# Two output tiles by quarters in turn at the start of seven dense products

## The chip, the cores and the metric

The kernel runs on one core of a Trainium2 chip. The metric is device time in microseconds (us) of one execution, shown as the median of three runs.

## What is computed

The reference is a stack of three blocks over one sequence of 1024 positions with 1024 channels, in float32:

```python
x = first_block(...)    # S5 mixer layer, then a spatial-gating (SGU) layer
x = second_block(...)   # state-space (SSD) + retention mixer, then a gated MLP
return third_block(...) # mLSTM + wide convolution, merged, then a gated side input
```

What matters here are its dense products, each of 1024 positions by some 1024 input channels. Seven of them take as operand something that is normalised, gated or mixed right before:

```python
h = rmsnorm(x, norm_g[0]);  proj = h @ s5_w_in            # first half: s5_branch
y = gelu(s5_mixer(...));    y * sigmoid(y @ s5_w_glu + b) # s5_glu
x = x + (sgu_mixer(u, v) * silu(gate)) @ sgu_w_out        # sgu_out
h = rmsnorm_2(x, norm1_w);  proj = h @ w_in               # its part for the convolution: xbc
x = x + concat([y_ssd, y_ret]) @ w_out                    # the y_ret half: out_ret
yb = (silu(c) * silu(zb)) @ w_pw2 + b_pw2                 # yb
x = x + merged @ w_out                                    # out3
```

## The kernel before, in words

Everything is held with channels on the 128 partitions. A dense product makes output tiles of 128 channels by 1024 positions, eight or more of them per product. A tile adds up eight operand tiles k = 0 to 7 (128 input channels each). To keep float32 precision on TensorE, operand and weight are both split in a high and a low part: for each k the tile takes high weight times high operand, high times low, and low times high, each in two halves of 512 positions, which is six matmuls per k and 48 per output tile (`pe_tile`, L437, matmul at L456).

Output tiles are numbered through the whole program, and even and odd ones take turns in two places: two PSUM buffers (`proj_ps`), two buffers of raw weights, two of high and two of low weights. Four counters link the engines:

- `w_split`: the weights of a tile are split. In most products GpSimd does it (`split_tile`, L416: high part at L423, then low part at L426). It starts on the weights of a tile when the tile two before it is finished (L421), because that one used the same buffers. In the first S5 product ScalarE makes the high part (`weight_hi`, L402, at L407) behind its own eviction of that earlier tile, and VectorE the low part (`weight_lo`, L409, at L413).
- `psum_free`: tiles are taken out of PSUM, in order. A tile starts when the tile two before it was taken out (L448). Who takes it out differs: ScalarE (`store_tile`, L484), or VectorE (`scale_tile`, L497; `add_tile`, L541; in `merge_dve`, L1775).
- `h_ready`: operand tiles are split. ScalarE makes the high part (`split_hi`, L598), VectorE the low part (`split_lo`, L605), one k after the other; TensorE waits for each k (L451).
- `proj_done`: output tiles are finished.

The waits for weights and PSUM stand at the first k of a tile:

```python
            if first == 0:
                pe.wait_ge(psum_free, tile + (2 if alone else 1))
                pe.wait_ge(w_split, tile + 3)
            for k in range(first, end):
                pe.wait_ge(h_ready, hb + k + 1)
```

Each engine runs its own list in the order written. TensorE takes the output tiles of a product one after the other (`project_pe`, L464, a loop over pairs). `pe_tile` can also run a quarter of a tile (`part`, two of the eight k); the kernel does that already in places, for example the first two tiles of `down0`, which run by halves in turn.

Three more places touch the argument. In the xbc product a small product (`spread_pe`, L712, at L715) stands between the first and the second tile; VectorE copies its result at L794 and then works on the finished tiles. In `sgu_dve` (L933) VectorE first makes operand tiles 0 to 4 of sgu_out (`gated`, L955) and only then takes the last tile of the product before, sgu_gate, out of PSUM (L497). In `merge_dve` (L1764) VectorE makes the low parts of operand tiles 0 to 6 of out3 before it takes the last tile of yb out (L1775); in `convb_act` (L1675) ScalarE makes seven high parts for yb before it stores the last tile of ya (L484).

Of the kernel before, what the change touches and what calls it, by code (L numbers as in the profile page):

```python
# [120 lines left out]
S5_LEAD = 6  # L121
S5_BESIDE = ((("s5_branch", 6),), (("s5_branch", 7), ("s5_gate", 0)), *[(("s5_gate", m),) for m in range(1, 7)])
S5_TILES = [("s5_branch", m) for m in range(S5_LEAD)] + [x for step in S5_BESIDE for x in step] + [("s5_gate", 7)]
# [149 lines left out]
def build(nc, t, out, scratch, blocks=(1, 2, 3)):  # L273

    plan = Plan(blocks)
    with ExitStack() as ctx:
        sems = {}

        def S(name):

            if name not in sems:
                sems[name] = ctx.enter_context(nc.semaphore(name))
            return sems[name]
# [74 lines left out]
        def pairs(e, n):  # L358

            if n == 1:  # L360
                yield 0, range(1)
            else:
                with e.Fori(0, n // 2) as i:
                    yield i, range(2)
# [4 lines left out]
        def place(name, i, s):  # L369

            if isinstance(i, int):
                n = plan.at[name][2 * i + s]
                return n, n // 2, n % 2
            n = plan.p[name]["t0"] + s
            return i * 2 + n, i + n // 2, n % 2
# [58 lines left out]
        def tile_ps(name, i, s, alone):  # L434
            return PP[1] if alone else PP[place(name, i, s)[2]]

        def pe_tile(pe, name, i, s, alone=False, part=None):  # L437
            p = plan.p[name]
            kt, t0 = p["kt"], p["t0"]
            first, end = (0, kt) if part is None else (2 * part, 2 * part + 2)  # L440
            hi, lo = (AUhi, AUlo) if p["src"] in ("au0", "au2") else (Hhi, Hlo)
            hb = plan.hb[p["src"]][0]
            tile, _, slot = place(name, i, s)
            ps = tile_ps(name, i, s, alone)
            at = KT - 2 if p["src"] == "p" else 0
# [6 lines that stand above are left out]
                if k == kt - 1 and s == 0 and p["after_other"]:  # L452
                    pe.wait_ge(psum_free, t0 + 2)
                for n, (a, b) in enumerate(((whi, hi), (whi, lo), (wlo, hi))):
                    for h in range(2):
                        mm = nc.tensor.matmul(ps[:, h * HALF:(h + 1) * HALF], a[slot][:, k, :],  # L456
                                              b[:, at + k, h * HALF:(h + 1) * HALF],
                                              start=(k == 0 and n == 0), stop=(k == kt - 1 and n == 2))
                if k < kt - 1 and isinstance(i, int) and LAST_READER.get(name) == 2 * i + s:
                    mm.then_inc(S("h_freed"), 1)  # L460
            if end == kt:
                mm.then_inc(proj_done, 1)

        def project_pe(pe, name, first=0):  # L464
            n = plan.p[name]["n"]
            tail = 2 if name in LAST_READER else 0
            for i, steps in pairs(pe, n - first - tail):
                for s in steps:
                    pe_tile(pe, name, i, s + first)
            for s in range(tail):  # L470
                pe_tile(pe, name, n // 2 - 1, s)

        def store_tile(act, name, i, s, func, bias=None, subchunks=False, alone=False):

            tile = place(name, i, s)[0]
            turn, u = stage_place(name, i, s)
            act.wait_ge(proj_done, tile + 3)
            act.wait_ge(stored[u], turn * 16 + 16)
            dst, src = st[u][:, :], tile_ps(name, i, s, alone)[:, :]
            if subchunks:  # L480
                dst = dst.rearrange("p (s c) -> p c s", s=SUB)
                src = src.rearrange("p (c s) -> p c s", s=SUB)
            if bias is None:
                a = nc.scalar.activation(dst, src, func)  # L484
            else:
                a = nc.scalar.activation(dst, src, func, bias=PC[:, ds(i * 2 + s, 1), ROW[bias]])
            a.then_inc(psum_free, 1)
            act.wait_ge(psum_free, tile + 3)
            act.dma_start(scratch[name][ds(i * (2 * P) + s * P, P), :], st[u][:, :]).then_inc(stored[u], 16)
# [176 lines left out]
        def norm_full_pe(pe, name):  # L666
            b = plan.nb[name]
            for k in range(KT):
                pe.wait_ge(S("sq_ready"), b["sq_ready"] + k + 1)
                for h in range(2):  # L670
                    mm = nc.tensor.matmul(PS[:, h * HALF:(h + 1) * HALF], ones[:, :],
                                          nsq[k % 2][:, h * HALF:(h + 1) * HALF], start=(k == 0), stop=(k == KT - 1))
                mm.then_inc(S("sq_summed"), 1)
# [356 lines left out]
        def prologue_pe(pe):  # L1030
            pe.wait_ge(S("consts_set"), 1)
# [2235 lines left out]
        @block.sync  # L3267
        def _(sp):
            s5_prep_sync(sp)
            prologue_sync(sp)  # L3270

            s5_sync(sp)
            s5_glu_sync(sp)
            project_load(sp, "s5_glu", first=2)
            for n in ("s5_out", "sgu_v"):
                project_load(sp, n)
            sgu_sync(sp)
            project_load(sp, "sgu_out", first=2)

            for n in ("xbc", "dt"):  # L3280
                project_load(sp, n)
            ssd_prep_sync(sp)
            project_load(sp, "z")
            ssd_sync(sp)
            ret_sync(sp)
            for s in range(2):
                load_tile(sp, "out_ret", 0, s)
            sp.wait_ge(S("mx_stored"), 32 * NCH)
            operand_load(sp, "ret", rt_in, ks=range(OB))
            operand_load(sp, "ret", rt_in, gate="g", gates=ros, ks=range(OB, KT))  # L3290
            project_load(sp, "out_ret", first=2)
            mlp_sync(sp)
            p_sync(sp)

            block3_sync(sp)
            convb_sync(sp)
            project_load(sp, "out3")
            ple_sync(sp)
            project_load(sp, "ple_gate")
            epilogue_sync(sp)  # L3300
# [17 lines left out]
        @block.tensor  # L3318
        def _(pe):
            pe.sem_inc(proj_done, 2)  # L3320
            prologue_pe(pe)

            norm_full_pe(pe, "norm_g0")
            for name, m in S5_TILES[0:S5_LEAD]:
                pe_tile(pe, name, m // 2, m % 2)
            s5_pe(pe)
            project_pe(pe, "s5_glu")
            project_pe(pe, "s5_out")
            norm_deferred_pe(pe, "norm_g1", "sgu_v")
            project_pe(pe, "sgu_v", first=2)  # L3330
            sgu_pe(pe)
            project_pe(pe, "sgu_out")

            norm_merged_pe(pe, "norm1")
            pe_tile(pe, "xbc", 0, 0)
            spread_pe(pe, plan.nb["norm1"], 1, nrs, 0)
            pe_tile(pe, "xbc", 0, 1)
            project_pe(pe, "xbc", first=2)
            project_pe(pe, "dt")
            ssd_prep_pe(pe)  # L3340
            ssd_pe(pe)
            ret_pe(pe)
            project_pe(pe, "out_ret")
            mlp_pe(pe)
            for first in (0, 2):
                for m in range(2):
                    for part in (first, first + 1):
                        pe_tile(pe, "down0", 0, m, part=part)
            project_pe(pe, "down0", first=2)
            project_pe(pe, "down1")  # L3350
            project_pe(pe, "down2")

            norm_merged_pe(pe, "norm_g3", beside="ple")
            mlstm_prep_pe(pe)
            project_pe(pe, "za")
            mlstm_pe(pe)
            convb_pe(pe)
            project_pe(pe, "yb")
            project_pe(pe, "out3")
            norm_deferred_pe(pe, "ple_g", "ple_gate")  # L3360
            for m in range(2, last_k):
                pe_tile(pe, "ple_gate", m // 2, m % 2)
            last_tile_pe(pe, "final3")
# [99 lines left out]
```

## Time and profile before

| | |
|---|---|
| median of three runs | 3751.06 us (3749.05 to 3752.11) |
| profiled execution, its own time | 3755.77 us |
| its span of instructions | 3754.0 us |
| TensorE busy | 3556.3 us (95%) |
| VectorE, ScalarE, GpSimd busy | 2323.0, 1058.2, 800.3 us (62%, 28%, 21%) |
| TensorE's mean granted clock | 0.975 of full speed |

The profile was taken of one execution. PE is TensorE, DVE VectorE, ACT ScalarE, POOL GpSimd. A row of a timeline begins with the start in the span and how long the instructions took; in brackets at its end stands how long the engine was idle before, and what ended that. Positions in the span serve as names of places below: 42 is the start of s5_branch, 383 of s5_glu, 857 of sgu_out, 976 of xbc, 1747 of out_ret, 3456 of yb and 3547 of out3.

### The profile page before, as it was taken

Reading aid. Unit: us, or ns where it says so; the run is one execution under the profiler, and the core shown is the slowest. Engines: PE = TensorE matmul, PEld = TensorE weight load, DVE = VectorE, ACT = ScalarE, POOL = GpSimd, SP = SyncE. Lnnn points to the kernel's source line nnn. Section 1 sums busy time; section 2 is a strip of 40 time slices with the busy share of each in tenths; the row PEclk is TensorE's granted clock in tenths of the full one; section 3 lists DMA queues with packets and bytes.
Section 4 is the critical chain, followed back from the end, with each engine's and each line's share of the span. In section 5 each row is a group of like instructions: output and inputs, shape, how many; then the busy total and the mean of one; then the engine's idle time right before and its main releaser. Section 6 shows DMA issues by size and latency. Waiting matters only on the chain. (4 is left out here: it accounts for less than half of the span.)

```text
span 3754.0 us, 43805 instructions
## 1 busy us (share of the span) xinstructions
PE 3556.3 (95%) x16966; PEld 2908.2 (77%) x16966; DVE 2323.0 (62%) x2502; ACT 1058.2 (28%) x1266; POOL 800.3 (21%) x365
## 2 busy tenths in 40 slices
PE   6798999999899999998899999999999999999998
PEld 4687788887687787876788887887778788877786
DVE  7687452166670664455776665446469888877646
ACT  3355221121103332221333332113332122224222
POOL 0000534333233322232100001434100000014432
PEclk9899999999999999999999999999999999999998
DMA  3234313252115666553132234214433555554421
GB/s 129 68 86 124 108 50 111 98 161 84 34 51 164 162 162 157 152 134 134 51 85 78 75 85 150 83 46 133 152 126 127 167 163 163 152 192 165 159 95 62
DMA packets 546375, 438.93 MB, mean 117 GB/s; under 512 B 34184, under 2 KB 497416, under 8 KB 546208
## 3 DMA queue, kind: packets, MB, share of 16 engines
q1 hardware_dynamic: 481488, 305.47, 29.3%
q10 hardware_dynamic: 64720, 131.19, 9.5%
q8 instruction: 110, 1.80, 0.2%
q14 instruction: 57, 0.47, 0.0%
HBM read 302.54 MB, written 131.69 MB: 116 GB/s over the span
## 5 line engine op out<-in xcount | busy, mean ns | idle before, releaser
L456 PE MATMUL proj_ps<-Hhi,w_hi 128*128 128x512 f32 x3552 | 1143.5, 403 | 108.6 <-DVE Hlo L605 56.1
L456 PE MATMUL proj_ps<-Hlo,w_hi 128*128 128x512 f32 x3552 | 1107.4, 393 | 0.0
L456 PE MATMUL proj_ps<-Hhi,w_lo 128*128 128x512 f32 x3552 | 1103.4, 392 | 0.0
L423 POOL TENSOR_TENSOR w_hi<-w_raw,zero_col 128x1024 fp32r<-128x1024 f32 (+2 forms) x179 | 341.6, 1908 | 2885.6 <-PE proj_ps L456 2449.8
L456 PEld LDWEIGHTS proj_ps<-Hhi,w_hi 128*128 128x128 f32 x3552 | 661.4, 190 | 282.0 <-issue 70.2
L456 PEld LDWEIGHTS proj_ps<-Hlo,w_hi 128*128 128x128 f32 x3552 | 674.6, 190 | 144.7
L456 PEld LDWEIGHTS proj_ps<-Hhi,w_lo 128*128 128x128 f32 x3552 | 672.9, 189 | 144.8
L426 POOL TENSOR_TENSOR w_lo<-w_raw,w_hi 128x1024 fp32r<-128x1024 f32 (+2 forms) x179 | 456.5, 2550 | 25.5
L1112 DVE SCALAR_TENSOR_TENSOR WORK<-WORK,param_cols 128x1024 f32<-128x1024 f32 x240 | 311.8, 1299 | 19.8 <-issue 0.4
L484 ACT ACTIVATE stage<-proj_ps 128x1024 f32<-128x1024 f32 x112 | 130.3, 1163 | 578.5 <-PE proj_ps L456 577.5
L541 DVE TENSOR_TENSOR XT<-XT,proj_ps 128x1024 f32<-128x1024 f32 x64 | 78.1, 1220 | 255.2 <-PE proj_ps L456 255.2
L700 ACT ACTIVATE AUX<-XT 128x1024 f32<-128x1024 f32 (+1 forms) x47 | 49.9, 1061 | 319.2 <-DVE XT L541 293.6
L497 DVE TENSOR_TENSOR stage<-proj_ps,AUX 128x1024 f32<-128x1024 f32 x24 | 29.4, 1225 | 134.4 <-PE proj_ps L456 132.3
L605 DVE TENSOR_TENSOR Hlo<-WORK,Hhi 128x1024 fp32r<-128x1024 f32 x56 | 84.1, 1535 | 22.6 <-ACT Hhi L598 19.5
L413 DVE TENSOR_TENSOR w_lo<-w_raw,w_hi 128x1024 fp32r<-128x1024 f32 x64 | 78.1, 1222 | 20.1 <-ACT w_hi L407 16.7
L551 DVE TENSOR_TENSOR AUX<-AUX 128x1024 f32<-128x1024 f32 x31 | 74.9, 2415 | 25.0 <-ACT AUX L700 23.7
L505 ACT ACTIVATE stage<-stage 128x1024 f32<-128x1024 f32 x24 | 25.4, 1060 | 191.1 <-DVE stage L497 191.1
L598 ACT ACTIVATE Hhi<-WORK 128x1024 fp32r<-128x1024 f32 x56 | 58.1, 1056 | 74.8 <-DVE WORK L632 22.9
L407 ACT ACTIVATE w_hi<-w_raw 128x1024 fp32r<-128x1024 f32 x64 | 67.7, 1060 | 27.0 <-ACT stage L484 24.1
L456 PE MATMUL proj_ps<-AUhi,w_hi 128*128 128x512 f32 x224 | 69.5, 391 | 1.2 <-issue 1.0
L1966 DVE SCALAR_TENSOR_TENSOR WORK<-WORK,param_cols 128x1024 f32<-128x1024 f32 x36 | 68.0, 1888 | 2.7
L456 PE MATMUL proj_ps<-AUlo,w_hi 128*128 128x512 f32 x224 | 69.6, 392 | 0.0
(545 smaller groups left out, 4730.8 us busy)
## 6 DMA issues: line engine op xcount, KB each, us to landing
w_raw<-in_w_in SPq DMA_DIRECT2D x101, 512.0 KB, 4.5
w_raw<-in_sgu_w_in SPq DMA_DIRECT2D x24, 512.0 KB, 3.9
w_raw<-in_w_out SPq DMA_DIRECT2D x24, 512.0 KB, 4.0
mid_au<-AUX ACTq DMA_DIRECT2D x22, 512.0 KB, 3.2
w_raw<-in_s_w_in SPq DMA_DIRECT2D x16, 512.0 KB, 4.4
WORK<-mid_acs SPq DMA_DIRECT2D x8, 1024.0 KB, 17.1
mid_qkv<-stage ACTq DMA_DIRECT2D x16, 512.0 KB, 5.0
WORK<-mid_qkv SPq DMA_DIRECT2D x16, 512.0 KB, 6.2
```

Source lines behind the costliest of these rows:

```text
L407: nc.scalar.activation(whi[slot][:, :, :], raw[slot][:, :, :], ACT.Copy).then_inc(S("w_hi_ready"), 1)
L413: engine.tensor_tensor(wlo[slot][:, :, :], raw[slot][:, :, :], whi[slot][:, :, :].bitcast(F32), ALU.subtract)\
L423: nc.gpsimd.tensor_tensor(whi[slot][:, 0:kt, :], w, zero_col[:, 0:1].unsqueeze(2).to_broadcast([P, kt, P]), ALU.add)
L426: nc.gpsimd.tensor_tensor(wlo[slot][:, 0:kt, :], raw[slot][:, 0:kt, :], whi[slot][:, 0:kt, :].bitcast(F32), ALU.subtract).then_inc(w_split, 1)
L456: mm = nc.tensor.matmul(ps[:, h * HALF:(h + 1) * HALF], a[slot][:, k, :], b[:, at + k, h * HALF:(h + 1) * HALF], start=(k == 0 and n == 0) ...
L484: a = nc.scalar.activation(dst, src, func)
L541: nc.vector.tensor_tensor(x, x, o.unsqueeze(1), ALU.add).then_inc(psum_free, 1)
L551: nc.vector.tensor_tensor(nsq[0], nsq[0], nsq[1], ALU.add).then_inc(S("sq_added"), 1)
L598: nc.scalar.activation(Hhi[:, k, :], src, ACT.Copy, scale=scale).then_inc(hhi_ready, 1)
L605: m = nc.vector.tensor_tensor(dst, src, part.bitcast(F32), ALU.subtract)
L1112: m = nc.vector.scalar_tensor_tensor(out=acc, in0=u[:, j:j + SEQ], scalar=col(f"convb_w{j}", k), in1=acc, op0=ALU.mult, op1=ALU.add)
L1966: nc.vector.scalar_tensor_tensor(out=acc, in0=u, scalar=xbcol(f"w{j}", k), in1=acc, op0=ALU.mult, op1=ALU.add)
```

## The change

The first two output tiles of seven products run by quarters in turn: the first tile takes operand tiles 0 and 1, then the second tile takes the same two, then the first takes 2 and 3, and so on. In xbc the small product that stood between the two tiles follows them. Nothing else moves: the lists of the other engines, the loads and all the waits stay as they are.

```diff
+        def first_two_pe(pe, name):
+            for part in range(4):
+                for s in range(2):
+                    pe_tile(pe, name, 0, s, part=part)
...
             norm_full_pe(pe, "norm_g0")
-            for name, m in S5_TILES[0:S5_LEAD]:
+            first_two_pe(pe, "s5_branch")
+            for name, m in S5_TILES[2:S5_LEAD]:
                 pe_tile(pe, name, m // 2, m % 2)
             s5_pe(pe)
-            project_pe(pe, "s5_glu")
+            first_two_pe(pe, "s5_glu")
+            project_pe(pe, "s5_glu", first=2)
...
             sgu_pe(pe)
-            project_pe(pe, "sgu_out")
+            first_two_pe(pe, "sgu_out")
+            project_pe(pe, "sgu_out", first=2)
 
             norm_merged_pe(pe, "norm1")
-            pe_tile(pe, "xbc", 0, 0)
+            first_two_pe(pe, "xbc")
             spread_pe(pe, plan.nb["norm1"], 1, nrs, 0)
-            pe_tile(pe, "xbc", 0, 1)
             project_pe(pe, "xbc", first=2)
...
             ret_pe(pe)
-            project_pe(pe, "out_ret")
+            first_two_pe(pe, "out_ret")
+            project_pe(pe, "out_ret", first=2)
...
             convb_pe(pe)
-            project_pe(pe, "yb")
-            project_pe(pe, "out3")
+            first_two_pe(pe, "yb")
+            project_pe(pe, "yb", first=2)
+            first_two_pe(pe, "out3")
+            project_pe(pe, "out3", first=2)
             norm_deferred_pe(pe, "ple_g", "ple_gate")
```

Two places show it in the lists themselves. First TensorE's list at the start of sgu_out, in the kernel before: the last low-weight matmuls of the product ahead (`proj_ps1`, the odd PSUM buffer), the loop's entry, and the first tile (`proj_ps0`) with its first and second operand tile.

```order
L456 MATMUL proj_ps1<-Hhi,w_lo1 128x512 x2
L363 UNCONDITIONAL_BRANCH
L363 ISA
L449 REGISTER_ALU [waits psum_free]
L456 MATMUL proj_ps0<-Hhi,w_hi0 128x512 [waits h_ready,w_split]
L456 MATMUL proj_ps0<-Hhi,w_hi0 128x512
L456 MATMUL proj_ps0<-Hlo,w_hi0 128x512 x2
L456 MATMUL proj_ps0<-Hhi,w_lo0 128x512 x2
L456 MATMUL proj_ps0<-Hhi,w_hi0 128x512 [waits h_ready]
```

The same place with the change, from the first tile's second operand tile on:

```order
L456 MATMUL proj_ps0<-Hhi,w_hi0 128x512 [waits h_ready]
L456 MATMUL proj_ps0<-Hhi,w_hi0 128x512
L456 MATMUL proj_ps0<-Hlo,w_hi0 128x512 x2
L456 MATMUL proj_ps0<-Hhi,w_lo0 128x512 x2
L456 MATMUL proj_ps1<-Hhi,w_hi1 128x512 [waits h_ready,w_split,psum_free]
L456 MATMUL proj_ps1<-Hhi,w_hi1 128x512
L456 MATMUL proj_ps1<-Hlo,w_hi1 128x512 x2
L456 MATMUL proj_ps1<-Hhi,w_lo1 128x512 x2
L456 MATMUL proj_ps1<-Hhi,w_hi1 128x512 [waits h_ready]
```

After two operand tiles of the first tile the second tile begins, with its waits for weights and for PSUM; before, six more operand tiles of the first tile stood ahead of them.

Second, TensorE's list in xbc before, at the end of the first tile: its last operand tile, the small product (`mix_ps`), and the second tile's beginning.

```order
L456 MATMUL proj_ps0<-Hhi,w_hi0 128x512 [waits h_ready]
L456 MATMUL proj_ps0<-Hhi,w_hi0 128x512
L456 MATMUL proj_ps0<-Hlo,w_hi0 128x512 x2
L456 MATMUL proj_ps0<-Hhi,w_lo0 128x512 x2
L715 MATMUL mix_ps<-AUX,ones 128x512 [waits rstd_ready]
L715 MATMUL mix_ps<-AUX,ones 128x512
L456 MATMUL proj_ps1<-Hhi,w_hi1 128x512 [waits h_ready,w_split,psum_free]
```

And with the change, at the end of both tiles (line numbers are five higher there): the second tile's last operand tile, the small product, and the loop with the third tile.

```order
L456 MATMUL proj_ps1<-Hhi,w_hi1 128x512 [waits h_ready]
L456 MATMUL proj_ps1<-Hhi,w_hi1 128x512
L456 MATMUL proj_ps1<-Hlo,w_hi1 128x512 x2
L456 MATMUL proj_ps1<-Hhi,w_lo1 128x512 x2
L720 MATMUL mix_ps<-AUX,ones 128x512 [waits rstd_ready]
L720 MATMUL mix_ps<-AUX,ones 128x512
L363 UNCONDITIONAL_BRANCH
L363 ISA
L449 REGISTER_ALU [waits psum_free]
L456 MATMUL proj_ps0<-Hhi,w_hi0 128x512 [waits h_ready,w_split]
```

The small product now stands between the second and the third tile. The end of the first tile, which starts the split of the third tile's weights, stands two operand tiles ahead of the end of the second.

## Rows read from the trace of the kernel before

**Rows 1.** The page's head and its busy times: us, share of the span, instructions.

```profile
span 3754.0 us, 43805 instructions
PE 3556.3 (95%) x16966; PEld 2908.2 (77%) x16966; DVE 2323.0 (62%) x2502; ACT 1058.2 (28%) x1266; POOL 800.3 (21%) x365
```

**Rows 2.** Waits of PE: who for whom, us in total, times, longest.

```profile
PE proj_ps L456 <- DVE Hlo L605: 56.1, 26, 14.1
```

**Rows 3.** Windows, two tiles each: length, busy PE PEld DVE ACT POOL, clock, DMA.

```profile
42.32:71.04 28.72, 25.56 (x96) 19.46 (x97) 26.45 (x62) 11.15 (x11) 0.00 (x0) 0.91 0.07 24
383.07:407.68 24.61, 24.61 (x96) 20.09 (x97) 7.88 (x5) 3.46 (x3) 11.48 (x4) 0.88 0.69 235
857.28:889.17 31.89, 25.45 (x98) 19.78 (x96) 22.71 (x22) 7.71 (x8) 8.54 (x4) 0.89 0.39 125
976.03:1006.48 30.45, 26.71 (x100) 19.54 (x101) 25.78 (x23) 7.37 (x7) 4.30 (x2) 0.94 0.06 18
1747.04:1777.45 30.41, 25.14 (x97) 18.97 (x97) 22.87 (x18) 8.13 (x8) 4.55 (x2) 0.94 0.56 190
3456.33:3481.58 25.25, 22.43 (x96) 17.94 (x97) 16.58 (x11) 11.55 (x12) 9.10 (x4) 1.00 0.58 204
3546.86:3573.30 26.44, 23.67 (x97) 19.07 (x96) 16.54 (x10) 2.12 (x2) 10.36 (x4) 0.94 0.14 40
```

**Rows 4.** Timeline of POOL in out_ret: start, us, instruction, idle before and its end.

```profile
1766.81 1.89 POOL L423 TENSOR_TENSOR w_hi<-w_raw,zero_col 128x1024 fp32r<-128x1024 f32 x1 [22.14 <-PE proj_ps L456]
1768.85 2.66 POOL L426 TENSOR_TENSOR w_lo<-w_raw,w_hi 128x1024 fp32r<-128x1024 f32 x1
1777.69 1.89 POOL L423 TENSOR_TENSOR w_hi<-w_raw,zero_col 128x1024 fp32r<-128x1024 f32 x1 [6.18 <-PE proj_ps L456]
```

**Rows 5.** Timeline of DVE at the end of xbc's operand.

```profile
989.71 2.54 DVE L605 TENSOR_TENSOR Hlo<-AUX,Hhi 128x1024 fp32r<-128x1024 f32 x2
```

**Rows 6.** Timeline of POOL in xbc.

```profile
994.08 1.89 POOL L423 TENSOR_TENSOR w_hi<-w_raw,zero_col 128x1024 fp32r<-128x1024 f32 x1 [35.01 <-PE proj_ps L456]
996.11 2.41 POOL L426 TENSOR_TENSOR w_lo<-w_raw,w_hi 128x1024 fp32r<-128x1024 f32 x1
```

**Rows 7.** Timeline of ACT, then of DVE, in s5_branch.

```profile
60.36 2.06 ACT L484 ACTIVATE stage<-proj_ps 128x1024 f32<-128x1024 f32 x1 [1.44 <-PE proj_ps L456]
...
62.90 1.06 ACT L407 ACTIVATE w_hi<-w_raw 128x1024 fp32r<-128x1024 f32 x1 [0.47 <-ACT stage L484]
...
67.66 1.22 DVE L413 TENSOR_TENSOR w_lo<-w_raw,w_hi 128x1024 fp32r<-128x1024 f32 x1
```

**Rows 8.** Timeline of POOL in s5_glu.

```profile
385.99 3.17 POOL L426 TENSOR_TENSOR w_lo<-w_raw,w_hi 128x1024 fp32r<-128x1024 f32 x1
...
409.96 3.19 POOL L426 TENSOR_TENSOR w_lo<-w_raw,w_hi 128x1024 fp32r<-128x1024 f32 x1
```

**Rows 9.** Timeline of DVE, then of POOL, in sgu_out.

```profile
867.82 1.22 DVE L497 TENSOR_TENSOR stage<-proj_ps,AUX 128x1024 f32<-128x1024 f32 x1
...
891.45 2.39 POOL L426 TENSOR_TENSOR w_lo<-w_raw,w_hi 128x1024 fp32r<-128x1024 f32 x1
```

**Rows 10.** Timeline of ACT, then of POOL, in yb.

```profile
3460.52 1.00 ACT L484 ACTIVATE stage<-proj_ps 128x1024 f32<-128x1024 f32 x1
...
3483.86 3.20 POOL L426 TENSOR_TENSOR w_lo<-w_raw,w_hi 128x1024 fp32r<-128x1024 f32 x1
```

**Rows 11.** Timeline of DVE, then of POOL, in out3.

```profile
3554.33 1.27 DVE L1775 SCALAR_TENSOR_TENSOR WORK<-proj_ps,param_cols,WORK 128x1024 f32<-128x1024 f32 x1
...
3563.89 2.39 POOL L426 TENSOR_TENSOR w_lo<-w_raw,w_hi 128x1024 fp32r<-128x1024 f32 x1
```

**Rows 12.** Timeline of PE at idle stretches elsewhere in the program.

```profile
200.92 1.39 PE L3183 MATMUL proj_ps<-WORK 128*128 128x128 f32 x6 [2.32 <-DMA WORK<-mid_s_branch]
...
284.95 2.02 PE L3183 MATMUL proj_ps<-WORK 128*128 128x128 f32 x16 [2.54 <-DMA WORK<-mid_s_branch]
```

**Rows 13.** Windows right behind these: columns as in the windows above.

```profile
201.20:204.60 3.40, 3.40 (x18) 3.40 (x17) 2.59 (x5) 1.98 (x7) 0.00 (x0) 0.50 0.65 103
...
286.50:289.90 3.40, 2.25 (x21) 2.06 (x19) 3.07 (x6) 1.37 (x5) 0.00 (x0) 1.00 0.50 101
```

## The prediction

> **What bounds the kernel now.** I read the page first: TensorE is busy 95% of the span [rows 1], so only its idle time and its half-speed stretches can be won. The list of waits says who causes the idle time in dense products: mostly the low part of an operand tile, 56.1 us in 26 places [rows 2]; that is what this change can reach. Then I took one window per product, from the start of its first tile to the end of its second [rows 3]. The reader should see three numbers in each: the length, TensorE's busy time (the rest is idle), and the granted clock. A tile behind the start takes 10.88 us: GpSimd starts on the next weights when a tile ends, and two such starts stand at 1766.81 and 1777.69 [rows 4]. Two tiles so take 21.76 us at full clock, a quarter of a tile 2.72, one operand tile of one output tile 1.36. The clock adds its part: 1.2 instead of 2.4 GHz doubles a stretch, so a window with clock c loses (1 - c) times its length. In out_ret that is 0.06 x 30.41 = 1.8 us.
>
> **What the quarters give, and what they cost.** While an operand arrives slowly, TensorE has two pieces of work per operand tile instead of one. If nothing else is late, the two tiles then end 21.76 us plus the loss by the clock after their start; I use this bound wherever the last operand tile is there before the last two quarters (in xbc it is there at 992.25 [rows 5]). Against this stand two waits. First, **the third tile's weights**. Their split starts when the first tile ends. Before, a whole second tile (10.88 us) covered it; now only one quarter, 2.72 us. A split takes 1.89 + 2.66 us and ends 4.70 us after its start with the pause between [rows 4]; with 2.41 it is 4.44 [rows 6], with 3.19 or 3.20 (VectorE at work beside it) some 5.2 [rows 8, 10]. It starts 0.24 us behind the tile's end (1777.69 against the 1777.45 where the window closes [rows 3, 4]). So TensorE stands still for 2.0 us (4.44 + 0.24 - 2.72), 2.2 us, or 2.75 us. Second, **the second tile's PSUM**: it begins after one quarter instead of four, and whatever took the previous product's last tile out of PSUM late now stops TensorE, with the quarters queued behind it.
>
> The seven products, each up to the start of its third tile:
>
> - s5_branch: 42.32 + 21.76 + 0.09 x 28.72 = 66.7 instead of 71.04. But the third tile's weights come from ScalarE and VectorE. The first tile ends at 63.95; eviction from 64.15 for 2.06, a pause of 0.48, high part 1.06, low part 1.22 [rows 7], so 69.0 (VectorE itself gets there at 67.66, as before). Gain **2.0**, with a stall of 2.3. What follows starts when TensorE gets there and shifts along.
> - s5_glu: nothing to win, TensorE has no idle time in its window. The second tile's weights are ready at 385.99 + 3.17 = 389.16 [rows 8]; a first quarter at half clock takes 5.4 and ends at 388.5, so 0.7 us of waiting, then the third tile's split of 5.2 us: loss 0.7 + 2.75, **3.5** in all.
> - sgu_out: the first quarter ends at 860.0. The second tile needs VectorE's L497, which ends at 869.04 [rows 9]. Before, TensorE used 864 to 869 for the first tile. After: 869.1 + seven quarters (19.04) + a restart at half clock. That restart costs some 2 us (1.8 in out_ret, 2.6 in s5_branch, 2.9 in s5_glu [rows 3]; I take 2.2, the bounds 0 and 3): 890.3 against 889.17, then a stall of 2.0 (2.39 [rows 9]). Loss **3.1**.
> - xbc: 976.03 + 21.76 + 1.8 = 999.6. The small product that moved behind both tiles takes at most 1.8 (the first tile ends 0.24 before GpSimd's start at 994.08 [rows 6]; from there to the window's end are 12.64, a tile is 10.88), to 1001.4, and covers most of the split, which ends at 996.9 + 0.24 + 4.44 = 1001.6. Before 1006.48: gain **4.9**. VectorE's copy and the work on tiles behind it start some 5 us later, but ScalarE empties PSUM, and VectorE is off the path; if that cover were gone, the 5 us would come back.
> - out_ret: 1747.04 + 21.76 + 1.8 = 1770.6, then 2.2 of stall: 1772.9 against 1777.45. Gain **4.5**.
> - yb: the second tile waits for ScalarE's eviction, which ends at 3461.52 [rows 10]; seven quarters from there, 3480.6, then 2.75 of stall, against 3481.58. Loss **1.8**.
> - out3: TensorE's idle time of 2.8 us lies late: it runs seven operand tiles and then waits for the last one, which ScalarE and VectorE make behind L1775. Now it runs a quarter, to 3549.6, and waits for L1775, which ends at 3555.60 [rows 11]. 3555.65 + 19.04 + 2.1 for the restart = 3576.8 against 3573.30, then 2.0 (2.39 [rows 11]). Loss **5.5**.
>
> The sum without the clock at the stalls: -2.0 + 3.5 + 3.1 - 4.9 - 4.5 + 1.8 + 5.5 = **+2.5 us**. The number of matmuls does not change, and no DMA is moved; loads of weights hang on the splits, as before.
>
> **The clock at the stalls.** Six stalls of 2.0 to 2.75 us are new (in xbc the small product leaves 0.2). What a stall of that size does to the clock, the trace shows both ways: behind an idle time of 2.32 us at 200.92 the clock is 0.50 for 3.4 us, behind one of 2.54 at 284.95 it is 1.00 [rows 12, 13]. A half-speed stretch of 3.4 us costs 1.7. I take four of six falling: 6.8 us; the bounds are 0 and 10.2. The Trainium skill, "TensorE: Matmul & The Clock Gate", section "Why this matters for your kernels", warns only of idle gaps longer than these; by it the clock would fall behind none of the six and the sum would stay at +2.5. The row at 200.92 differs from it, so the measurement decides here.
>
> Together 2.5 + 6.8 = +9.3 us. Made against the profiled execution (3755.77, its span 3754.0, about 1.8 around it) that is 3765.1; that execution lies 4.7 above the median of the runs shown, 3751.06, so the prediction is 3751.06 + 9.3 = **3760.4**.
>
> **Rivals.**
>
> - *The stalls come, the clock stays.* For it: the row at 284.95, stalls barely as long as it. Time: 3751.06 + 2.5 = 3753.6, no change.
> - *The third tile is not late, faster.* If the third tile's weights were there when the second tile ends, all these stalls fall away: s5_branch -4.3, s5_glu +0.7, sgu_out +1.1, xbc -5.1, out_ret -6.8, yb -1.0, out3 +3.5, together -11.9: 3739.2. It decides at a split of 2.5 us or less after the first tile's end (2.72 - 0.24). Against it: the shortest split in these rows is 4.44, and its start is tied to the first tile's end by L421.
> - *Gains are swallowed, losses stay.* If the 4.9 in xbc and the 4.5 in out_ret meet a later wait on VectorE or a DMA that does not move, they are lost: 3760.4 + 9.4 = 3769.8. For it: VectorE starts its work in xbc 5 us later. Against: behind both products TensorE again works through tiles for a hundred us and more, and VectorE is busy only 62% of the span.
> - *The change does nothing*, since operands are not late: excluded by the idle time in [rows 3] (5.3 us in out_ret).
>
> **How the numbers follow.** 0.2% of the time (7.5 us) is about what a measurement of this kernel tells from no change. Forecast 0.60, clock stays 0.24, faster 0.08, swallowed gains 0.08. The forecast's own range is 3755 to 3764 (two to six falls, and 2 us for the restarts); some 0.7 of it lies beyond 7.5 us, the rest within. So slower 0.42 + 0.08 = 0.50, within 0.42 (0.18 + 0.24), faster 0.08. For eight in ten the range takes in the case without the clock, and leaves out the faster case and the far end of the last: 3750 to 3767.
>
> **What would show it.** In the profile of the changed kernel TensorE should be idle 2.0 to 2.8 us before the third tile of s5_branch, s5_glu, sgu_out, out_ret, yb and out3, with GpSimd's low part as releaser (VectorE's L413 line in s5_branch), and new idle times of about 9 us before 869 in sgu_out, 6 us before 3556 in out3 and 1 us in yb and s5_glu, all before the second tile's first quarter. The idle time between operand tiles in xbc and out_ret should be gone, and their third tiles should start about 4.9 and 4.5 us earlier measured from their first. The clock's rows should show half speed behind about four of the stalls. The prediction is wrong if TensorE goes from the second tile to the third without idle time, if the second tile of sgu_out or out3 starts before L497 or L1775 ends, or if the time is below 3744.

## The result and the profile after

The changed kernel takes 3760.9 us (median of 11 runs, 3755.0 to 3768.1), the kernel before 3751.06 us. The ratio is 1.0023 with a 95% interval of [1.0014, 1.0032], so +5 to +12 us: **slower by a quarter of a per cent**. Predicted was 3760.4 us. All numbers of lines in after.py behind L471 are 5 higher (L610 is L605 of before).

First the page, its head and TensorE's busy time, of the changed kernel:

```profile
span 3753.3 us, 43775 instructions
...
PE 3548.9 (95%) x16966; PEld 2903.6 (77%) x16966; DVE 2333.9 (62%) x2502; ACT 1058.0 (28%) x1266; POOL 817.3 (22%) x365
```

A trap lies here. Against [rows 1] the span is 0.7 us *shorter*, in a kernel whose median is 9.8 us longer. The parts tell it: TensorE's idle time, span less busy, rose from 3754.0 - 3556.3 = 197.7 to 3753.3 - 3548.9 = 204.4 us, and the same 16966 matmuls were busy 7.4 us less, at a mean granted clock of 0.976 instead of 0.975. This one execution took 3755.0 us, the fastest of the 11; the one shown of before lies 4.7 us above its median. Idle time is no firm measure either: a second profile of the old order (the control below) has 3754.8 - 3552.3 = 202.5 us of it. So spans of single profiles are not compared here, but stretches, and for these too one profile is good to a few us only.

The windows from the first tile's start to the third's, after the change (length, busy time of PE, PEld, DVE, ACT, POOL, granted clock, DMA share, GB/s), answer to [rows 3]:

```profile
42.14:68.83 26.69, 24.45 (x96) 19.67 (x97) 24.64 (x51) 12.50 (x12) 0.00 (x0) 0.90 0.05 21
381.62:409.63 28.01, 23.95 (x96) 19.05 (x96) 7.89 (x5) 4.58 (x4) 10.97 (x5) 0.93 0.57 195
857.57:891.91 34.34, 23.18 (x91) 18.36 (x91) 22.50 (x20) 7.42 (x7) 9.14 (x5) 0.85 0.29 95
978.90:1004.45 25.55, 25.46 (x100) 19.86 (x100) 17.06 (x16) 8.43 (x8) 4.30 (x3) 0.93 0.00 1
1743.70:1769.37 25.67, 23.61 (x97) 19.07 (x97) 21.13 (x17) 8.16 (x8) 4.56 (x3) 0.93 0.59 204
3446.99:3474.16 27.17, 22.62 (x96) 17.76 (x97) 18.10 (x11) 11.55 (x12) 9.88 (x5) 1.00 0.49 167
3541.16:3572.38 31.22, 23.56 (x97) 18.73 (x96) 15.40 (x10) 2.12 (x2) 10.31 (x5) 0.95 0.06 17
```

Lengths, before and after, beside the terms of the prediction:

| product | before | after | change | predicted |
|---|---|---|---|---|
| s5_branch | 28.72 | 26.69 | -2.0 | -2.0 |
| s5_glu | 24.61 | 28.01 | +3.4 | +3.5 |
| sgu_out | 31.89 | 34.34 | +2.5 | +3.1 |
| xbc | 30.45 | 25.55 | -4.9 | -4.9 |
| out_ret | 30.41 | 25.67 | -4.7 | -4.5 |
| yb | 25.25 | 27.17 | +1.9 | +1.8 |
| out3 | 26.44 | 31.22 | +4.8 | +5.5 |
| sum | | | +0.9 | +2.5 |

A second profile of the changed kernel, described further down, has windows of 26.68, 28.04, 35.69, 26.35, 26.33, 27.16 and 31.61 us: -2.0, +3.4, +3.8, -4.1, -4.1, +1.9 and +5.2, a sum of +4.1 against the same profile of before.

TensorE's list of waits shows what changed places. Columns: waiting tile and line, who released it, us in total, times, longest:

```profile
PE proj_ps L456 <- DVE Hlo L610: 33.0, 7, 14.1
PE proj_ps L456 <- issue: 26.4, 6, 11.3
...
PE proj_ps L456 <- POOL w_lo L426: 10.8, 5, 2.6
PE proj_ps L456 <- DVE stage L502: 9.4, 1, 9.4
...
PE proj_ps L456 <- DVE WORK L1780: 5.9, 1, 5.9
```

The wait for operand tiles fell from 56.1 us in 26 places [rows 2] to 33.0 in 7. Of these 23 us, some 14 lie in s5_branch, xbc, out_ret and yb, where the quarters do what they are for; the other 9 lie in sgu_out and out3, where TensorE now stands in another wait meanwhile. New are five waits for the third tile's low part (10.8 us, none over 2.6; the sixth, 2.25 us in s5_branch, is under "issue", and so is one of 1.5 us for the second tile's weights in s5_glu) and two waits for PSUM, 9.4 us in sgu_out and 5.9 in out3.

One stall step by step, in out_ret. The timeline of GpSimd, then of TensorE (start, us, instruction, idle before and its end):

```profile
1764.67 1.89 POOL L423 TENSOR_TENSOR w_hi<-w_raw,zero_col 128x1024 fp32r<-128x1024 f32 x1 [23.33 <-PE proj_ps L456]
1766.71 2.61 POOL L426 TENSOR_TENSOR w_lo<-w_raw,w_hi 128x1024 fp32r<-128x1024 f32 x1
...
1769.37 0.73 PE L456 MATMUL proj_ps<-Hhi,w_hi 128*128 128x512 f32 x2 [2.06 <-POOL w_lo L426]
```

The first tile's end lets GpSimd start at 1764.67; it is done at 1769.32, TensorE goes on at 1769.37. The second tile had ended 2.06 us earlier.

### The profile page after: what moved, and what is told of

It is laid out like the page before. It is cut to its first block, busy times and chain, and to the rows that moved or that the text cites. A ratio compares the mean times of both kernels' runs of the same rounds, so it can differ in the third digit from the quotient of the medians.

```text
span 3753.3 us, 43775 instructions
## 1 busy us (share of the span) xinstructions
PE 3548.9 (95%) x16966; PEld 2903.6 (77%) x16966; DVE 2333.9 (62%) x2502; ACT 1058.0 (28%) x1266; POOL 817.3 (22%) x365
## 4 chain that ended last, share of the span: by engine, by line
PE 40%; issue 5%; DVE 2%; POOLq 1%; ACT 1%; DMA 1%; DVEq 0%; SPq 0%; POOL 0%; ACTq 0%
PE proj_ps L456 26%; PE proj_ps L2683 6%; PE mix_ps L2683 5%; POOLq L425 1%; PE mix_ps L1476 1%; DMA w_raw<-in_w_proj_a 0%; PE proj_ps L1490 0%; ACT stage L489 0%; PE proj_ps L1341 0%; PE mix_ps L1335 0%; PE proj_ps L1335 0%; PE mix_ps L1464 0%; PE mix_ps L1474 0%; DVE WORK L1117 0%; POOL w_lo L426 0%
## 5 line engine op out<-in xcount | busy, mean ns | idle before, releaser
L456 PE MATMUL proj_ps<-Hhi,w_hi 128*128 128x512 f32 x3552 | 1141.2, 403 | 116.3 <-DVE Hlo L610 33.0
L456 PE MATMUL proj_ps<-Hlo,w_hi 128*128 128x512 f32 x3552 | 1106.9, 393 | 0.0
L456 PE MATMUL proj_ps<-Hhi,w_lo 128*128 128x512 f32 x3552 | 1104.2, 392 | 0.0
L423 POOL TENSOR_TENSOR w_hi<-w_raw,zero_col 128x1024 fp32r<-128x1024 f32 (+2 forms) x179 | 354.3, 1979 | 2869.4 <-PE proj_ps L456 2443.4
L456 PEld LDWEIGHTS proj_ps<-Hhi,w_hi 128*128 128x128 f32 x3552 | 661.4, 190 | 287.9 <-issue 81.6
L456 PEld LDWEIGHTS proj_ps<-Hlo,w_hi 128*128 128x128 f32 x3552 | 673.9, 190 | 144.3
L456 PEld LDWEIGHTS proj_ps<-Hhi,w_lo 128*128 128x128 f32 x3552 | 673.3, 190 | 144.9
L1117 DVE SCALAR_TENSOR_TENSOR WORK<-WORK,param_cols 128x1024 f32<-128x1024 f32 x240 | 311.7, 1299 | 19.8 <-issue 0.4
L502 DVE TENSOR_TENSOR stage<-proj_ps,AUX 128x1024 f32<-128x1024 f32 x24 | 29.4, 1224 | 134.4 <-PE proj_ps L456 132.3
L610 DVE TENSOR_TENSOR Hlo<-WORK,Hhi 128x1024 fp32r<-128x1024 f32 x56 | 86.2, 1572 | 22.2 <-ACT Hhi L603 18.6
L510 ACT ACTIVATE stage<-stage 128x1024 f32<-128x1024 f32 x24 | 25.4, 1060 | 189.6 <-DVE stage L502 189.6
L456 PE MATMUL proj_ps<-AUhi,w_hi 128*128 128x512 f32 x224 | 69.5, 391 | 1.2 <-issue 1.0
L456 PE MATMUL proj_ps<-AUlo,w_hi 128*128 128x512 f32 x224 | 69.6, 392 | 0.0
L456 PE MATMUL proj_ps<-AUhi,w_lo 128*128 128x512 f32 x224 | 69.5, 392 | 0.0
```

The costliest lines, as they stand in the source:

```text
L423: nc.gpsimd.tensor_tensor(whi[slot][:, 0:kt, :], w, zero_col[:, 0:1].unsqueeze(2).to_broadcast([P, kt, P]), ALU.add)
L610: m = nc.vector.tensor_tensor(dst, src, part.bitcast(F32), ALU.subtract)
L1117: m = nc.vector.scalar_tensor_tensor(out=acc, in0=u[:, j:j + SEQ], scalar=col(f"convb_w{j}", k), in1=acc, op0=ALU.mult, op1=ALU.add)
```

## Experiments

The order of the first two tiles is written as a string: "0" is the next quarter of the first tile, "1" the next quarter of the second. The change is 01010101. Times stand against runs of the kernel before that were made beside them. The code shown is cut down, "..." marking a gap, and stands against the changed kernel where nothing else is said.

**The old order again, as control.**

```diff
-            first_two_pe(pe, "out_ret")
-            project_pe(pe, "out_ret", first=2)
+            project_pe(pe, "out_ret")
...
```

(the same for the other six products)

> All seven products in the old order: the kernel before, run beside the others for its granted clock. Theory (the third-tile stalls cost time directly and also through the clock): time within 0.1% of 3751 us, and the mean granted clock of its runs above the 0.9738 of the changed kernel's eleven runs by about 0.002, which is the 7 to 9 us that the measured +9.8 us hold beyond the waits. Rival (all of the +9.8 is idle time, the clock is the same): mean granted clock 0.9738, and the changed kernel's waits sum to +9.8 instead of the +1 that its profile shows.

Measured: 3755.43 us against 3753.81, ratio 1.000 [0.999, 1.001]. The mean granted clock of its 11 runs is 0.9758, of the changed kernel's 0.9738: 0.002 of 3755 us are 7.5 us (a mean over the span, idle time included, so rather too much). That agrees with the theory and not with its rival, an equal clock. A second profile of the same order also says how firm one window is. In its windows of out_ret and out3

```profile
1746.07:1780.26 34.19, 27.44 (x97) 20.54 (x98) 22.87 (x18) 8.13 (x8) 4.56 (x2) 0.86 0.49 169
...
3550.81:3575.64 24.83, 22.06 (x98) 17.94 (x96) 16.51 (x10) 2.12 (x2) 10.36 (x4) 1.00 0.14 42
```

out_ret takes 3.8 us more than in [rows 3] (TensorE waits 3.0 us for one of its operand tiles, and the clock was 0.86), out3 1.6 less (clock 1.00). A term read from one profile can be off by that much where a transfer or the clock has a part in it; xbc and yb came out at 30.49 and 25.26, as before.

**The three products that gain, alone.**

```diff
-            first_two_pe(pe, "s5_glu")
-            project_pe(pe, "s5_glu", first=2)
+            project_pe(pe, "s5_glu")
...
```

(the same for sgu_out, yb and out3)

> Quarters only in s5_branch, xbc and out_ret. Theory: third tiles of these earlier by 2.0, 4.8 and 4.7 us as in the changed kernel, two stalls of 2.0 to 2.3 us with half a chance each of 1.7 us at half clock: 3751 - 11.5 + 1.7 = 3741 us, range 3738 to 3744. Rival (gains of these products are swallowed by later waits): 3749 to 3753 us, with new idle time of TensorE on VectorE or a DMA behind them.

Measured: 3744.17 us against 3753.81, -9.6; ratio 0.9971 [0.9959, 0.9983]. Forecast was -10. The gains reach the end; they are not swallowed.

**The four products that lose, alone.** The mirror image:

```diff
-            first_two_pe(pe, "out_ret")
-            project_pe(pe, "out_ret", first=2)
+            project_pe(pe, "out_ret")
...
```

(the same for s5_branch and xbc)

> Quarters only in s5_glu, sgu_out, yb and out3. Theory: third tiles later by 3.4, 2.5, 1.9 and 4.8 us, and four stalls of 1.8 to 2.6 us with half a chance each of 1.7 us at half clock: 3751 + 12.6 + 3.4 = 3767 us, range 3764 to 3771. Rival (the clock does not care about the stalls): 3763 to 3764 us. Rival (losses are made up by later slack): under 3758 us.

Measured: 3772.39 us against 3753.81, +18.6; ratio 1.0045 [1.0031, 1.0059], so +12 to +22; forecast was +16, with a range of 13 to 20. Nothing is made up by later slack. The two halves add up: -9.6 + 18.6 = +9.0, beside the +9.8 of the whole change.

**The first tile ends earlier.** Nothing is taken out, but two quarters instead of one lie between the ends of the two tiles.

```diff
-            for part in range(4):
-                for s in range(2):
-                    pe_tile(pe, name, 0, s, part=part)
+            part = [0, 0]
+            for c in "01010011":
+                pe_tile(pe, name, 0, int(c), part=part[int(c)])
+                part[int(c)] += 1
```

> All seven products by quarters, but the first tile ends two quarters (5.44 us) before the second, in the order 0 1 0 1 0 0 1 1. Theory: the split of 4.4 to 5.2 us is covered, so the six stalls of 1.8 to 2.6 us before the third tiles are gone, and the waits of the second tiles for their PSUM (some 9.4 us in sgu_out, 5.9 in out3) stay. Against the changed kernel -2.3, -2.6, -1.8, -0.3, -1.3 (0.8 us of waiting for the last operand tile of out_ret), -2.6, -1.8 = -12.6 us and the clock that hung on the stalls: 3739 to 3743 us. Rival (the clock's loss is not tied to the stalls): -12.6 alone, 3748 us. Rival (the stalls are no cost, the second tiles' waits are all of it): 3757 us or more.

Measured: 3746.35 us against 3753.81, -7.5; ratio 0.998 [0.9971, 0.9989]; against the change's +9.8 that is 17 us. The gain over the kernel before is a little less than the 8 to 12 us that the expectation comes to. The timeline of GpSimd in out_ret:

```profile
1755.99 1.89 POOL L423 TENSOR_TENSOR w_hi<-w_raw,zero_col 128x1024 fp32r<-128x1024 f32 x1 [21.62 <-PE proj_ps L456]
1758.03 2.67 POOL L426 TENSOR_TENSOR w_lo<-w_raw,w_hi 128x1024 fp32r<-128x1024 f32 x1
1761.44 2.08 POOL L423 TENSOR_TENSOR w_hi<-w_raw,zero_col 128x1024 fp32r<-128x1024 f32 x1 [0.75 <-PE proj_ps L456]
```

The split ends at 1760.70, the second tile at 1761.2 (GpSimd's next start, 1761.44, stands some 0.24 behind a tile's end). The split is covered, and TensorE's waits for GpSimd's low part are gone from its list. The waits for PSUM are not (rows of the same list; line numbers behind the helper are 2 higher here):

```profile
PE proj_ps L456 <- DVE stage L504: 7.7, 1, 7.7
...
PE proj_ps L456 <- DVE WORK L1782: 5.9, 1, 5.9
```

One stall did not go, as expected of all six: in s5_branch TensorE still stood for 2.6 us; an experiment further down takes it up.

**The second tile waits its turn.** The change, but TensorE has quarters of the first tile to do until the second's PSUM is free.

```diff
-            first_two_pe(pe, "sgu_out")
+            first_two_pe(pe, "sgu_out", "00110011")
...
-            first_two_pe(pe, "out3")
+            first_two_pe(pe, "out3", "00011011")
```

> The changed kernel, but in sgu_out the order 0 0 1 1 0 0 1 1 and in out3 the order 0 0 0 1 1 0 1 1, so that TensorE has first-tile quarters to do until the second tile's PSUM is free. Theory (the second tile's PSUM wait is the loss there): the waits of 9.4 and 5.9 us fall to under 2 us, third tiles 5 us (sgu_out) and 9 us (out3) sooner after the start than in the changed kernel, no stall before them; about 14 us less waiting than the changed kernel, near 3746 us against 3754 us for the kernel before. Rival (the operand's last tile, not PSUM, holds these products): less than 4 us from the changed kernel, near 3759 us.

Measured: 3742.1 us against 3750.47, -8.4; ratio 0.9981 [0.9971, 0.9991]. In the list of waits the 9.4 us on VectorE's L502 are gone, and out3's 5.9 are

```profile
PE proj_ps L456 <- DVE WORK L1782: 0.5, 1, 0.5
```

So the PSUM waits were real losses, together with the two stalls that the same orders cover: 18 us against the change for two strings. How much of it belongs to each of the two, this run does not separate.

**Each product its own order.**

```diff
-            first_two_pe(pe, "s5_glu")
-            project_pe(pe, "s5_glu", first=2)
+            project_pe(pe, "s5_glu")
...
-            first_two_pe(pe, "yb")
+            first_two_pe(pe, "yb", "01010011")
```

(so for s5_branch, xbc and out_ret too; sgu_out and out3 as in the last one)

> Each product its own order: s5_glu as before; s5_branch, xbc, out_ret and yb 0 1 0 1 0 0 1 1; sgu_out 0 0 1 1 0 0 1 1; out3 0 0 0 1 1 0 1 1. Theory (no term is left but the gains): third tiles against the kernel before -2.0 (VectorE's part of s5_branch's third weights holds it), 0, -2.7, -4.8, -6.1, -0.7, -4.4 = -20.7 us, and one or two half-clock stretches fewer: 3731 us against 3754 us, range 3727 to 3737. Rival (what the operands no longer hold up, other waits take back): 3740 us or more, with longer waits on VectorE or DMA in the scans that follow.

Measured: **3730.13 us against 3750.47**, ratio 0.9951 [0.9935, 0.9967]: faster than both kernels. Its windows, in the same sequence of products without s5_glu (for sgu_out, out_ret and out3 up to the second tile's end, where the third's weights are ready):

```profile
42.13:68.79 26.66, 24.50 (x96) 19.70 (x97) 24.60 (x51) 13.13 (x12) 0.00 (x0) 0.90 0.05 21
851.36:880.52 29.16, 24.35 (x98) 19.13 (x96) 23.79 (x22) 8.49 (x8) 9.44 (x4) 0.88 0.38 126
967.37:992.94 25.57, 25.57 (x100) 20.41 (x101) 17.01 (x15) 8.38 (x8) 5.35 (x3) 0.90 0.03 7
1729.95:1755.46 25.51, 24.25 (x97) 19.18 (x98) 21.65 (x17) 8.15 (x8) 4.55 (x2) 0.93 0.61 206
3438.28:3462.91 24.63, 22.61 (x96) 17.75 (x96) 15.12 (x10) 11.30 (x12) 10.05 (x4) 1.00 0.49 171
3528.35:3550.91 22.56, 22.09 (x98) 17.96 (x97) 16.24 (x10) 2.12 (x2) 10.37 (x4) 1.00 0.09 24
```

Against [rows 3]: -2.1, -2.7, -4.9, -4.9, -0.6 and -3.9, together -19.1 of the measured -20.3.

**The stall that stayed, in s5_branch.** The kernel of the last experiment, with VectorE's low part of the third tile's weights (`weight_lo(dve, nc.vector, 2)`) moved ahead in `s5_prep_dve`:

```diff
+            weight_lo(dve, nc.vector, 2)
             ts(x, Lr(1), -1.0, None, ALU.add)
...
             ts(sp_F2, sp_F2, nsg, None, ALU.mult)
-            weight_lo(dve, nc.vector, 2)
```

> As e4_order_per_product, and VectorE makes the low part of s5_branch's third weights ahead of the last third of the S5 preparation. Theory (VectorE's place in its program, not the split's length, leaves the stall of 2.6 us in s5_branch): the stall is gone, third tile 2.5 us earlier, 2 to 4 us less than e4_order_per_product. Rival (ScalarE's high part or the eviction holds it): stall stays over 2 us, same time.

Measured: 3731.35 us against 3750.47, ratio 0.9953 [0.9938, 0.9968]: no gain. The stall did leave the third tile, but it stands before the fourth, where VectorE makes the next low part after the rest of its preparation (TensorE, then VectorE):

```profile
80.16 0.47 PE L456 MATMUL proj_ps<-Hhi,w_hi 128*128 128x512 f32 x1 [2.77 <-ACT stage L491]
...
78.84 1.22 DVE L413 TENSOR_TENSOR w_lo<-w_raw,w_hi 128x1024 fp32r<-128x1024 f32 x1
```

The row names ScalarE's L491, but that was done at 79.35 (77.42 + 1.93), the low part at 80.06: VectorE released it. Behind this stall the clock is 0.79 in the 8 us of the profile; behind the one before the third tile, in the last experiment, it was 1.00. The theory was right on who holds the tile and wrong on what that is worth.

**The change once more, and with a shorter cover.** The first is the changed kernel without an edit. The second lets the last quarters take turns by single operand tiles, so that 1.36 instead of 2.72 us lie between the two tiles' ends (`only=k` makes `pe_tile` run one operand tile; the lines for that are left out):

```diff
-            for part in range(4):
+            for part in range(3):
                 for s in range(2):
                     pe_tile(pe, name, 0, s, part=part)
+            for k in (6, 7):
+                for s in range(2):
+                    pe_tile(pe, name, 0, s, only=k)
```

> The changed kernel itself, on the chip of e8 and with a second profile of its clock. Theory (a stall of 1.8 to 2.6 us costs its length and, in more than half of the cases, 1.7 us at half clock behind it): time 8 to 11 us above the kernel before, idle time of TensorE 195 to 200 us, half clock behind three to five of the six stalls, not the same ones as in the first profile. Rival (the clock falls by the place, not by chance of the moment): the same three, in s5_glu, yb and out3.

> The changed kernel, but the last quarters alternate by single operand tiles, so that one operand tile (1.36 us) instead of a quarter (2.72 us) lies between the first tile's end and the second's. Theory: each stall before a third tile grows by 1.36 us, to 3.2 to 3.9 us, in xbc from 0.1 to 1.5; together +9.5 us of waiting, and one to three more stalls with half clock behind: 10 to 15 us above e7. Rival (something else than the first tile's end starts the split): stalls unchanged and within 3 us of e7. Rival (the clock adds nothing): 8 us or less above e7.

Measured: the change again 3760.86 us against 3751.09 (ratio 1.0027 [1.0016, 1.0039]), the shorter cover 3779.45 (1.0075 [1.0061, 1.0088]), 18.6 above it, more than the 10 to 15 expected. In the list of waits of the shorter cover (L458 is L456 of the change)

```profile
PE proj_ps L458 <- POOL w_lo L426: 19.1, 6, 4.0
```

the stalls grew from 10.8 us in five to 19.1 in six; the sixth is one of 1.4 us in xbc, and the other five grew by 1.4 each: as long as the theory says. The run of the change itself missed one part of its expectation: TensorE's idle time is 203.9 us in its profile, not 195 to 200. What the stalls do to the clock stands in the 8 us behind each. In the old order TensorE goes on without a stall at these places, and in both profiles of it the clock is 1.00 in the same row of all seven products; two of them:

```profile
407.68:415.68 8.00, 8.00 (x37) 6.63 (x36) 5.11 (x2) 1.12 (x1) 5.09 (x2) 1.00 0.23 61
...
3481.58:3489.58 8.00, 8.00 (x37) 6.63 (x36) 4.15 (x3) 2.01 (x2) 5.09 (x2) 1.00 0.70 270
```

Then the change in its first profile (s5_branch, s5_glu, sgu_out, out_ret, yb, out3):

```profile
68.83:76.83 8.00, 8.00 (x35) 6.63 (x36) 6.60 (x41) 1.56 (x2) 0.00 (x0) 1.00 0.42 132
409.63:417.63 8.00, 8.00 (x29) 6.54 (x30) 7.04 (x3) 0.00 (x0) 5.98 (x2) 0.82 0.27 79
891.91:899.91 8.00, 8.00 (x35) 6.64 (x36) 6.71 (x5) 1.06 (x1) 5.98 (x2) 1.00 0.27 77
1769.37:1777.37 8.00, 8.00 (x35) 6.65 (x36) 7.68 (x6) 1.79 (x2) 5.45 (x2) 1.00 0.34 95
3474.16:3482.16 8.00, 8.00 (x28) 6.51 (x29) 5.00 (x4) 2.01 (x2) 5.99 (x2) 0.79 0.94 327
3572.38:3580.38 8.00, 8.00 (x28) 6.43 (x29) 5.27 (x3) 1.06 (x1) 5.17 (x2) 0.79 0.35 101
```

Then the same places of the same program in its second profile:

```profile
68.55:76.55 8.00, 8.00 (x35) 6.63 (x36) 6.60 (x41) 1.48 (x2) 0.00 (x0) 1.00 0.42 132
407.89:415.89 8.00, 8.00 (x28) 6.42 (x29) 7.02 (x3) 0.00 (x0) 5.96 (x2) 0.79 0.28 83
891.82:899.82 8.00, 8.00 (x28) 6.48 (x29) 6.71 (x5) 1.06 (x1) 5.97 (x2) 0.79 0.28 83
1776.57:1784.57 8.00, 8.00 (x28) 6.43 (x29) 7.68 (x6) 1.79 (x2) 5.45 (x2) 0.79 0.34 97
3483.09:3491.09 8.00, 8.00 (x28) 6.44 (x29) 4.29 (x4) 2.01 (x2) 5.97 (x2) 0.79 0.85 273
3581.72:3589.72 8.00, 8.00 (x28) 6.42 (x29) 5.26 (x3) 1.06 (x1) 5.16 (x2) 0.79 0.39 112
```

Three falls, then five: 8 of 12. A row at 0.79 has lost 0.21 x 8 = 1.7 us, so 4.8 us in the first profile and 8.4 in the second.

The rival, that the clock falls by the place (s5_glu, yb and out3), does not hold: sgu_out and out_ret fell too, and in the run of the four losing products the clock stayed up in s5_glu and out3, while it fell behind sgu_out and yb:

```profile
410.19:418.19 8.00, 8.00 (x35) 6.64 (x36) 7.03 (x3) 0.00 (x0) 5.98 (x2) 1.00 0.30 80
...
3591.50:3599.50 8.00, 8.00 (x35) 6.60 (x36) 5.27 (x3) 1.06 (x1) 5.17 (x2) 1.00 0.38 104
```

The profiles of the other orders hold the same stalls as far as they keep them, and fewer falls: 2 of 4 in this one, 0 of 2 with the three gainers, 1 of 4 where the second tile waits its turn, 0 of 1 in each of the two orders that keep the stall of s5_branch alone. Over all seven profiles that is 11 of 24. The place is not without weight: none of the six in s5_branch fell, 11 of the 18 elsewhere did.

With the shorter cover all six rows show a fall, as these two do:

```profile
413.93:421.93 8.00, 8.00 (x24) 6.40 (x25) 7.02 (x3) 0.00 (x0) 5.97 (x2) 0.67 0.28 81
...
900.22:908.22 8.00, 8.00 (x28) 6.43 (x29) 6.70 (x5) 1.07 (x1) 5.99 (x2) 0.79 0.27 80
```

The half-clock stretch can be longer there too: 0.33 x 8 = 2.6 us behind s5_glu's stall of 4.0. Between the two profiles TensorE's idle time grew from 203.9 to 214.8 us, 10.9 where 9.5 was forecast, and the six rows lose 11.8 us instead of 8.4. Together that is less than 18.6; the profiled executions lie only 15.6 us apart, and why the medians differ by more than forecast is not settled.

## Why the prediction was right

- **The third tile's weights.** Right. Their split starts at the first tile's end, and one quarter covers too little of it. Stalls predicted at 2.0 to 2.75 us came out at 1.80 to 2.59, each up to 0.2 us shorter than its term (in out3 2.0 expected, 1.80 measured). Moving that end one quarter ahead removed five of the six stalls, moving it back by half a quarter lengthened all of them by 1.3 to 1.4 us.
- **The second tile's PSUM.** Right. The waits of sgu_out and out3 were expected at about 9 and 6 us and measured 9.4 and 5.9; with an order that has other work meanwhile they go. The term for out3 was 0.7 too large in the first profile (0.3 in the second): its restart cost 22.48 - 19.04 - 1.80 = 1.6 us (from 3549.90 to 3572.38, seven quarters and the stall taken off), not 2.1.
- **s5_glu and yb.** Right in size (+3.4 and +1.9). In s5_glu the wait for the second tile's weights was 1.5 us and not 0.7, because the first quarter ran only in part at half clock (4.7 us, not 5.4); the second tile began 6.1 us after the first, as forecast.
- **s5_branch.** The size was right (-2.0), the reason only half. The text led the stall back to the eviction at the first tile's end, with VectorE there in time. With the first tile ending some 3 us earlier (ScalarE's eviction starts 18.6 instead of 21.8 us after the first tile does) the stall stayed. VectorE's own list sets the earliest time: it starts the low part 25.3 to 25.4 us after the first tile's start in the kernel before, in the change and with the first tile ahead. In the change ScalarE's high part happens to be ready at the same moment (67.48, and VectorE starts at 67.51), so the eviction alone was not the cause. Once the low part is moved ahead, VectorE holds the fourth tile.
- **xbc and out_ret.** Right, -4.9 and -4.7 (-4.1 each in the second profile). The small product behind both tiles covers the split of xbc, which has 0.1 us of idle time left.
- **The sum without the clock.** +2.5 predicted; +0.9 and +4.1 measured, in two profiles of the change against the same one of before. With the control in the place of before (200.1 us in the seven windows, not 197.8) it is -1.5 and +1.7. So the sum is right within what profiles can tell, which is a few us, and no better.
- **The clock at the stalls.** Right in size, with some luck: four of six was the forecast, three and five were seen, 6.6 us on average against 6.8. By the 11 falls of 24 in all profiles it would be nearer 5. The Trainium skill, "TensorE: Matmul & The Clock Gate", section "Why this matters for your kernels", names idle gaps above some 3 us as those to avoid. The six stalls of 3.2 to 4.0 us agree with it (six falls of six). Of those of 1.8 to 2.6 us it does not warn, but 8 of 12 were followed by a fall in the change, and by the rule alone 6.6 us of the loss would have been missed.

With the first pair of profiles 0.9 + 6.6 = 7.5 us stand against +9.8 measured, inside the interval of 5 to 12; the rest is not placed. One wait in the state-space part grew in this profile by 1.6 us (VectorE's L2120 releases TensorE after 6.7 us, L2115 before after 5.1). It does go with the change: in the six kernels whose s5_glu runs by quarters it is 6.3 to 6.9 us, in the five others 3.4 to 5.2. How is not shown, and it does not explain the rest, since the stretch from xbc's third tile to out_ret's first is no longer for it (739.3 and 743.5 us in the two profiles of the change, 740.6 and 743.1 in those of the old order). That the forecast of 3760.4 lies within 1 us of the median is luck: the sum of the terms and the measured difference are each known to a few us only.

Of the rivals, "the clock stays" (3753.6) fell by the rows above, "the third tile is not late" (3739.2) by the stalls; the order with the first tile ahead, which makes it true by other means for all but s5_branch, comes within a few us of it (ratio 0.998, some 3744). "Gains are swallowed" (3769.8) fell by the run of the three gainers alone.

## What to carry to other kernels

Interleaving two tiles removes the waits for a late operand, but it also moves two other times: the first tile ends later, with less work behind it to cover what its end releases, and the second starts earlier, when its accumulator may still be full. So choose the order per place from three times in the trace (last operand tile, PSUM free, length of what starts at the first tile's end): here one order for all seven lost 10 us, and an order for each won 20. Where one pattern mixes gains and losses, the sum by places shows it before any run.

## What the runs showed that was not expected

The same stall at the same place of the same program costs its length in one execution and 1.7 us more in the next: behind out_ret's 2.06 us the granted clock was 1.00 in one profile and 0.79 in the other, behind sgu_out's 1.80 likewise. The stall of s5_branch (2.16 to 2.61 us) was followed by 1.00 in all six profiles that have it at this length, though it is longer than sgu_out's; why is open. With the shorter cover, at 3.6 us, it was followed by a fall. TensorE's busy time for the same matmuls differs by 9.8 us between two profiles of the changed kernel: its first is above, and of the second the page says

```profile
span 3762.6 us, 43775 instructions
...
PE 3558.7 (95%) x16966; PEld 2911.5 (77%) x16966; DVE 2339.9 (62%) x2502; ACT 1058.4 (28%) x1266; POOL 814.0 (22%) x365
```

while its idle time agrees within 0.5 us (3762.6 - 3558.7 = 203.9 against 204.4). That agreement is not the rule: the two profiles of the old order differ by 4.8 us in idle time (197.7 and 202.5) and by 4.0 in busy time. A change of 10 us in this kernel is seen in many runs, and in one profile only place by place.
